# Taps of a convolution block half a block later, attention slots kept for the tail, casts redistributed, phase masks made first

**Profile.** One profiled execution on the slowest core, in us unless ns is written; L12 is line 12 of the kernel. 1 busy time (PEld: TensorE's weight loads), 2 busy tenths in 40 slices (PEclk: granted clock), 3 DMA queues, 4 the chain that ended last, 5 costly groups with the idle time before them and its releaser, 6 DMA issues.

```text
span 3306.1 us, 43277 instructions; the slowest of 8 cores (3205.9 to 3306.1 us)
## 1 busy us (share of the span) xinstructions
PE 2613.3 (79%) x14110; PEld 1280.4 (39%) x14110; DVE 1188.4 (36%) x1799; ACT 848.4 (26%) x1731; POOL 730.2 (22%) x752
## 2 busy tenths in 40 slices
PE   6988797866999999985887889548899866987710
PEld 4533333322444444443444445324444433443300
DVE  3435565545211111121444455542333322322217
ACT  5734444434111111111433333301111111111100
POOL 0012233226311111110000000123343322333200
PEclk9999999978999999998998999769999988998855
DMA  9857877763889888889899998459999999999999
GB/s 239 128 74 107 130 110 105 118 109 113 122 124 142 127 127 127 126 143 210 156 142 190 148 166 168 140 147 237 260 247 248 266 258 242 241 280 249 269 296 325
DMA packets 132350, 591.48 MB, mean 179 GB/s; under 512 B 34096, under 2 KB 71088, under 8 KB 98480
## 3 DMA queue, kind: packets, MB, share of 16 engines
q0 software_dynamic: 72912, 455.49, 73.4%
q1 hardware_dynamic: 59232, 133.23, 13.2%
HBM read 1030.85 MB, written 225.97 MB: 380 GB/s over the span
## 4 chain that ended last, share of the span: by engine, by line
PE 52%; DMA 27%; DVE 8%; issue 4%; another core or an unknown queue 3%; ACT 2%; SPq 2%; POOL 1%; DVEq 0%; ACTq 0%; POOLq 0%
PE p_psG L1090 13%; DMA s_wdn<-w_dn,s_widx 10%; DMA s_wgu<-wguB,s_widx 5%; PE p_psY L2128 5%; PE p_PM L1406 4%; DMA s_U<-s_u 4%; PE p_psGt L2113 4%; PE p_psUp L2113 4%; PE p_psQ L435 3%; PE p_psYc L1098 3%; PE p_psYa L1093 3%; DMA s_yyH<-ysS 3%; DMA s_hD<-x 2%; SPq L937 2%
## 5 line engine op out<-in xcount | busy, mean ns | idle before, releaser
L1090 PE MATMUL p_psG<-s_xnT,s_wr 128*128 128x512 bf16 x2048 | 454.4, 380 | 0.0
L2113 PE MATMUL p_psGt<-s_wgu,s_XeT 128*128 x1008 | 396.2, 393 | 64.5 <-DMA s_wgu<-wguB,s_widx 59.5
L2113 PE MATMUL p_psUp<-s_wgu,s_XeT 128*128 x1008 | 395.9, 393 | 0.0
L2128 PE MATMUL p_psY<-s_wdn,s_actT 128*128 x1008 | 256.6, 413 | 113.4 <-DMA s_wdn<-w_dn,s_widx 113.0
L1090 PEld LDWEIGHTS p_psG<-s_xnT,s_wr 128*128 128x128 bf16 x2048 | 201.1, 98 | 244.4 <-issue 4.7
L1406 PE MATMUL p_PM<-s_wmix,s_mgt 128*128 128x512 bf16 x1024 | 242.3, 393 | 11.4 <-DMA s_mgt<-mergedS 7.9
L2196 DVE TENSOR_TENSOR s_hact<-p_psUp,s_sg 128x512 bf16<-128x512 f32 x63 | 43.6, 692 | 544.6 <-ACT s_sg L2171 544.6
L250 POOL DMA_DIRECT2D wguB<-w_gu x128 | 66.1, 520 | 686.6 <-PE p_PM L1492 455.3
L1171 DVE SCALAR_TENSOR_TENSOR s_s<-s_s,p_psYa 128x512 f32<-128x512 f32 x64 | 44.0, 687 | 481.2 <-PE p_psYa L1093 480.3
L2128 PEld LDWEIGHTS p_psY<-s_wdn,s_actT 128*128 128x128 bf16 x1008 | 103.6, 105 | 241.1 <-issue 153.5
L2016 POOL DMA_INDIRECT s_wgu<-wguB,s_widx x124 | 124.8, 1007 | 310.2 <-PE p_psUp L2113 285.5
(11 more groups left out here) (298 smaller groups left out, 3854.3 us busy)
## 6 DMA issues: line engine op xcount, KB each, us to landing
wguB<-w_gu POOLq DMA_DIRECT2D x128, 1024.0 KB, 18.3
s_wr<-w_ring POOLq DMA_DIRECT2D x77, 512.0 KB, 10.4
s_xtA<-x SPq DMA_DIRECT2D x16, 1024.0 KB, 16.3
s_hD<-x SPq DMA_DIRECT2D x16, 1024.0 KB, 32.6
h2S<-s_hD SPq DMA_DIRECT2D x16, 1024.0 KB, 22.2
s_yyH<-ysS POOLq DMA_DIRECT2D x16, 1024.0 KB, 25.9
s_htH<-h2S SPq DMA_DIRECT2D x12, 1024.0 KB, 21.3
y<-s_htH SPq DMA_DIRECT2D x12, 1024.0 KB, 10.7
```

Of the source, the lines that this page charges most:

```text
L1090: m = pe.matmul(ps[:], w[kind][:, kc, :], xnT[:, kc, ns], start=(kc == 0), stop=(kc == KC - 1))
L2113: m = pe.matmul(ps[:], XeT[i % 2][:, kc, :], wgu8[:, bass.ds(off + 2 * (kc * 2 * DE + o), 2 * DE)].bitcast(BF16), start=(kc == 0), stop=(k ...
L2128: m = pe.matmul(psY[n % 3][:], actT[i % 2][:, fc, :], wdn8[:, bass.ds(off + 2 * (fc * D + cg * 512), 1024)].bitcast(BF16), start=(fc == 0) ...
```

**Timings so far.**

| what | value |
|---|---|
| time, median of 3 runs | 3286.96 us (3280.83 to 3464.99) |
| profiled execution | 3307.32 us, span 3306.1 us on its slowest core, core 1 |
| spans of the cores in it | 3205.9 to 3306.1 us |
| PE busy | 2613.3 us, 79% of the span |
| DVE, ACT, POOL busy | 36%, 26%, 22% |
| chain that ended last | PE 52%, DMA 27%, DVE 8% |
| DMA | 591.48 MB, mean 179 GB/s |

**Reference program.**

```python
xn = rms_norm(h, norm_mix_g)
ca, cb, q, k, v, gl = jnp.split(xn @ w_in, splits, axis=-1)      # SEQ 2048, D 2048, CONV_CH 1024
# convolution branch
u = ca * sigmoid(cb)
u = depthwise_causal_conv(u, dw_w) + dw_b                        # 31 taps
y_conv = silu(layer_norm(u)) @ w_conv_out
# attention branch: 16 heads of 64, 2 key/value heads, window 128, T5 bias, sinks
y_attn = sliding_window_gqa(q, k, v, ...) @ w_attn_out
g = sigmoid(gl.reshape(B, T, 2, D))
h = h + (g[:, :, 0] * y_conv + g[:, :, 1] * y_attn) @ w_mix_out
h = h + memory_cross_attention(rms_norm(h), rms_norm(mem), ...)
h = h + hierarchical_moe(rms_norm(h), ..., w_expert_gu, w_expert_down)   # 32 experts, 2 per token
```

**Patch.**

- `conv_order`: the taps of block c-2 are placed in the first half of block c (before: those of block c-1 in its second half), one ahead of each pair of half projections. The attention slots follow the half projections at 228/128 per half projection, so that 228 of 269 are placed by the end of block 7 (before: 8/5 per step, 249). Behind block 7 come the taps of block 6 with 3 slots after each, 6 slots, the taps of block 7 in the same way, and the rest of the slots.
- Casts: 38 in this stage (one at each sixth slot instead of each seventh), 53 in the gate stage (4 at every second step, not 3 at each), 31 in the mix stage (2 a tile).
- Gate stage: VectorE makes the four phase masks ahead of clearing the retired semaphores, not behind it.

```diff
--- before.py
+++ after.py
@@ -566,27 +566,29 @@
 
     def conv_order(self):
 
-        steps = []
-        for c in range(8):
-            steps += [('proj', c, n, s) for n in range(2) for s in range(4)]
-            for k, (n, s) in enumerate(((2, 0), (2, 2), (3, 0), (3, 2))):
-                steps += [('taps', c - 1, k, 0)] if c > 0 else []
-                steps += [('proj', c, n, s), ('proj', c, n, s + 1)]
         out, a = [], 0
-        for g, x in enumerate(steps):
-            out.append(x)
-            while a < (g + 1) * 8 // 5:
+
+        def slots(to):
+
+            nonlocal a
+            while a < to:
                 out.append(('slot', a, 0, 0))
                 a += 1
-        for k in range(4):
-            end = (16 * NT + 13) - 3 * (4 - k)
-            while a < end:
-                out.append(('slot', a, 0, 0))
-                a += 1
-            out.append(('taps', 7, k, 0))
-        while a < 16 * NT + 13:
-            out.append(('slot', a, 0, 0))
-            a += 1
+        for c in range(8):
+            for n in range(4):
+                for s in range(0, 4, 2):
+                    if c >= 2 and n < 2:
+                        out.append(('taps', c - 2, 2 * n + s // 2, 0))
+                    for h in range(2):
+                        out.append(('proj', c, n, s + h))
+                        slots((16 * c + 4 * n + s + h + 1) * 228 // 128)
+        for c in (6, 7):
+            if c == 7:
+                slots(a + 6)
+            for k in range(4):
+                out.append(('taps', c, k, 0))
+                slots(a + 3)
+        slots(16 * NT + 13)
         return out
 
     def stage_attn_conv(self):
@@ -920,7 +922,7 @@
                 if what == 'taps':
                     pool_sum(g, n)
                     continue
-                if g % 7 == 3 and g < 256:
+                if g % 6 == 3 and g < 228:
                     self.precast(1)
                 if g > 0 and g % 8 == 0 and g <= 16 * NT:
                     pool_diag((g - 8) // 16, (g // 8 - 1) % 2)
@@ -1028,7 +1030,7 @@
             pool_centre(0)
             for j in range(KC):
                 if j > 0:
-                    self.precast(3)
+                    self.precast(4 if j % 2 else 3)
                 for n in range(4):
                     i = 4 * j + n
                     if i < 3:
@@ -1173,9 +1175,9 @@
             dve.scalar_tensor_tensor(out=s0[nb][:], in0=s0[nb][:], scalar=1.0, in1=psYc[nb][:], op0=ALU.add, op1=ALU.mult).then_inc(gated, 1)
 
         def dve_prog():
-            self.retire(*self.finished)
             for q in range(4):
                 dve.tensor_scalar(out=phase[:, q, :], in0=self.ones_f[:], scalar1=self.pc('quarter', q), scalar2=None, op0=ALU.mult).then_inc(phased, 1)
+            self.retire(*self.finished)
             for n in range(4):
                 dve_var(n)
             dve_scale(0)
@@ -1350,7 +1352,7 @@
             pool.dma_start(out=wxq[:].rearrange("p k c -> p (k c)"), in_=I['w_xq']).then_inc(wxq_loaded, 16)
             pool.dma_start(out=wxo[:].rearrange("p k c -> p (k c)"), in_=I['w_xo']).then_inc(wxo_loaded, 16)
             for i in range(NT):
-                self.precast((3 if i < 11 else 2) if i < NT - 2 else N_CASTS, m_full, done('o', i, 0))
+                self.precast(2 if i < NT - 2 else N_CASTS, m_full, done('o', i, 0))
                 if i == NT - 2:
                     pool.wait_ge(m_full, done('mix', NT - 1, 3))
                     pool.wait_ge(self.s_wB[0], 8 * 16 * (N_CASTS // NE))
```

**After the run.** New time over old: 1.0079, so slower.

The changed kernel takes 3318.79 us (median of 5 runs, 3303.0 to 3521.39) against 3286.96 us. The ratio to the kernel before is 1.0079, 95% interval 1.0041 to 1.0117: slower by 0.8%, where 3233 us, 1.6% faster, was forecast. In some executions of every kernel here the cores of one die are granted a lower clock and take some per cent longer (3521.39 us is one): the ratios leave these out, no ratio stands where too few others are left, and the stage times of such an execution are those of its cores 0 to 3, which were not slowed. The profiled execution has a span of 3317.8 us on core 1, and spans of 3251.2 to 3317.8 us on the eight cores.

A forecast was written before the change was run, and what follows sets the result against it. In the attention-and-convolution stage TensorE, running matmuls in program order, was held longest by waits for U. Sum: -58 (stage) -3 (masks) +6 (casts), about 54 us less, 3233 us; range 3205 to 3268.

The forecast's parts named there:

- the redistributed casts: Gate stage and the stage behind: added casts lose 8 us in the first, nine fewer gain 2 us in the second.
- Later taps remove the wait for the moves: Convolution stage: taps half a block later remove TensorE's wait for U, 58.4 us in 7 waits; stage about 58 us less.
- The small new waits: Attention-and-convolution stage: engines that caught up during the old waits show small new ones, 7 us lost.
- The 10 us that were to come back from the clock: Convolution stage: the clock falls after a wait and slows the next taps; without waits about 10 us return.
- Attention slots kept for the tail: Convolution stage's tail: 41 slots and 8 taps, about 20 us more; main part gives back about 17 us; net 3 us lost.
- The masks made first: Phase masks ahead of the clears: TensorE stood 7.04 us for them; about 3 us gained, as the statistics await the same clears.
- The other side: Gate stage: ring-weight waits of several us in each of 16 steps; moves and stores collide; 3310 us, no separate chance given.

**Why the prediction was wrong.**

**The main cause: the redistributed casts cost some 46 us, where the forecast put 6 us for them.** The change came out 0.8% slower and not 1.6% faster because the DMAs that turn expert weights into bf16, and that were added to the convolution stage and the gate stage, delayed the transfers for which TensorE waits there. The forecast had 8 us lost in the gate stage, 2 us gained behind it and nothing in the convolution stage. With the new order and the early masks alone, casts as before, the ratio to the kernel before was 0.9893 (0.9798 to 0.9988); with the casts moved as well it is 1.0079 (1.0041 to 1.0117). By the stages, mean of the cores:

- Gate stage, 45 to 53 casts: 695 to 737 us with the new order, 695 to 736 us with the casts alone on the old order. TensorE, busy in every microsecond of its middle before, waited 33.5 us for ring weights on core 1, 28.8 us on the mean core, where with 45 casts it did not wait for them on any core. The DMA share in the middle went from 0.90 to 1.01 and the rate from 129 to 132 GB/s. With 46 casts, in bursts of 4 and 2, the stage took 698.5 us: the number, not the burst, is in the main at fault. The prediction took the share of 0.83, a mean over the whole stage, for the room that was left; in the middle of the stage it stood at 0.90.
- From the gate stage's last projection to the first mix, 67 to 88 us: on core 1 the last store of merged tiles landed 72.4 us after its issue instead of 5.7 us, the loads that bring these tiles back were issued late, and TensorE was idle 27.0 us for them ahead of the first mix, a wait that did not exist before. This was not in the sum.
- Mix stage, 40 to 31 casts: 544 to 506 us. The prediction gave this 2 us; it gave back 38 us. With 38 casts left in it and the other stages' order as changed, it took 550 us. Its DMA share fell from 0.95 to 0.63 on core 1.
- Convolution stage, 37 to 38 casts, but one at each sixth attention slot instead of each seventh, so that 38 instead of 33 stand ahead of the last projection of the new order: 512 to 533 us with the new order, 534 to 602 us with the old one. The prediction passed over it. The two times of a pair are not known to be from one chip; by the spans of the kernel before, that can account for some 14 of the 68 us with the old order, but not for the 21 us with the new one, where the kernel before is the slower on the chip of the shorter time.

The first three make 24.8 us, the fourth 21 us with the new order: 46 us where 6 us were forecast. With the moves of U issued in four groups behind the stores, in both kernels, the same casts cost less: the ratio is 0.9906 (0.9868 to 0.9944) without and 0.9974 (0.993 to 1.0019) with them, some 22 us. Nothing of what was lost or gained ahead of the experts was lost or regained in them (951.1 and 949.8 us).

**Later taps remove the wait for the moves: right as a mechanism, its size taken from one core.** The prediction held that taps placed half a block later leave the moves of U time to land, and took off TensorE's whole wait for them. The wait is gone. But 58.4 us, the term of the sum, is that of core 1, the slowest of one execution; the other cores waited 21.3 to 46.3 us, and the mean was 36.7 us. The best of them:

```profile
PE p_psA L713 <- DVE s_u L822: 29.6, 17, 3.1
PE p_psC L725 <- DMA s_U<-s_u: 21.3, 3, 16.9
```

That is core 3 of the kernel before, with the same program. With order and masks alone the convolution stage got 48.4 us shorter on core 1 (558.4 to 510.0 us) and 22.5 us on the mean core, against some 61 us forecast; so the forecast would have been too good without the casts too. The small new waits forecast at 7 us were 10 us on core 1 with the casts of before (29.6 to 39.8 us for the gated product), and 32 us with those of the change. There ScalarE waited 27.9 us for the buffers of stores that landed late; with the moves issued in groups behind the stores this wait was 3.4 us and TensorE's for the gated product 42.9 us on that core. The 10 us that were to come back from the clock cannot be read by themselves: the granted clock over the projections was 0.95 before and 0.96 with order and masks alone, mean of the cores. The terms of the sum make 55 us, not the 54 us that were taken off; nothing hangs on it.

**Attention slots kept for the tail cost next to nothing net: right, with both sides larger.** The forecast was a tail 20 us longer for the slots and taps kept for it, with about 17 us given back in the main part. With 20 instead of 41 slots kept, the tail was 29 us shorter and the projections 29 us longer. The tail of the changed kernel got 24.4 us longer, although a wait of 13.4 us for the last moves had gone from it on core 1.

**The masks made first: the wait fell as forecast.** A gain of 3 us was forecast, and TensorE's wait for them fell from 7.04 to 2.0 us on core 1. What that is worth in time was not measured by itself.

**The other side.** The way that the prediction named as the strongest against the forecast, ring weights awaited in the gate stage and moves colliding with stores in the first half of each block, at 3310 us, is in the main what came. In part its price was luck: the waits came in 8 places of core 1's gate stage and not in each of 16 steps, and neither the late stores behind the gate stage nor the 38 us of the mix stage were in it. It lay outside the range, which ended at 3268 us. What spoke for it stood in the profile: TensorE at 100% in the middle of the gate stage, with the DMA share at 0.90 beside it.

The Trainium skill, page "Trainium Kernel Development and Optimization", section "Key Constraints", says that DMAs issued from SyncE, ScalarE and GpSimd run on the same 16 DMA engines and interleave. The traces agree: with eight more casts issued by GpSimd in the gate stage, the last store of merged tiles issued by SyncE landed after 72.4 instead of 5.7 us on core 1.

What stays open: by what way the casts of the convolution stage cost so much. Its DMA share over the projections was only 0.74 to 0.84, mean of the cores, so engines that are full throughout are not the reason; the pace of the casts and where they fall relative to a block's moves were changed together, and kernels with either pace of casts in the new order were not profiled on one chip. It is also open why regrouping the moves helps some cores and not others. One profile is one execution, and in this stage the cores of one execution differ by up to 40 us.

**What to carry to other kernels.**

Price background DMA work by the stage in which it is put, and look at the DMA share in the middle of the stage, not at its mean: 18% more casts cost 6% of a stage that was at 0.90, and taking nine out of the mix stage, at 0.95, gave back nearly as much. A wait that TensorE has on one core is not the kernel's: read it on all cores before it becomes the term of a sum. When a wait goes because its consumer is put later, ask what else those transfers now collide with; here it was, in part, the stores that free ScalarE's buffers.

**What the runs showed of the hardware that was not expected.**

- For this mix of casts, ring loads and stores the DMA engines of core 1 moved 129 GB/s at a share of 0.90 and 132 GB/s at 1.01 (core 0: 126 to 131 and 131 to 133 GB/s). The step from 0.90 to 1.01 was worth 2 to 3% more bytes.
- The share is not in proportion to the bytes: in the mix stage of core 1 it fell from 0.95 to 0.63 while the rate fell from 164 to 154 GB/s, and the median cast landed after 12.8 instead of 25.6 us.
- A 1 MB store from SBUF to DRAM that landed in 5.7 us with 45 casts in the gate stage took 72.4 us with 53 (core 1).
- With the old order the median 32 KB move between tiles in SBUF landed after 22.8 us with a cast at each sixth slot and 14.1 us at each seventh (core 0); with the new order it was 10.2 and 9.8 us. So it is not the casts alone that slow such moves, and what else it takes was not found.
